# Reordering the issue of slabs, weight splits and state-space work around the first and second S5 drive

**Profiler page.** One profiled execution on the slowest core, in us unless ns is written; L12 is line 12 of the kernel. 1 busy time (PEld: TensorE's weight loads), 2 busy tenths in 40 slices (PEclk: granted clock), 3 DMA queues, 4 the chain that ended last, 5 costly groups with the idle time before them and its releaser, 6 DMA issues.

```text
span 1171.3 us, 18359 instructions
## 1 busy us (share of the span) xinstructions
PE 1114.7 (95%) x7620; PEld 914.5 (78%) x7620; DVE 782.5 (67%) x1255; ACT 597.8 (51%) x927; POOL 117.3 (10%) x122
## 2 busy tenths in 40 slices
PE   7898999998999999999998999999999799999997
PEld 5766878776888888888777787878878678888786
DVE  5747774758666776566666896887578868555643
ACT  6466623244555555357555764345672277345441
POOL 0304141510000000000000000012104400000000
PEclk9899999999999999999999999999999999999999
DMA  8433321113555555455423554555441245555551
GB/s 311 161 110 105 126 91 58 53 55 120 167 199 180 174 173 184 153 192 187 144 91 108 215 201 160 184 181 194 161 161 57 74 162 172 188 181 192 187 195 55
DMA packets 49668, 177.50 MB, mean 152 GB/s; under 512 B 5648, under 2 KB 6288, under 8 KB 49328
## 3 DMA queue, kind: packets, MB, share of 16 engines
q1 hardware_dynamic: 49584, 176.32, 45.0%
HBM read 175.25 MB, written 1.05 MB: 151 GB/s over the span
## 4 chain that ended last, share of the span: by engine, by line
PE 80%; DVE 11%; ACT 6%; issue 2%; POOL 1%; DMA 1%; SPq 0%; DVEq 0%; ACTq 0%
PE wps L2666 22%; PE wps L2668 21%; PE wps L2667 21%; PE tps L2655 5%; DVE wlo L1802 2%; ACT whi L1406 1%; PE tps L2896 1%; DVE arena L2026 1%; PE tps L2901 1%; PE wps L3110 1%; PE tps L2712 1%; DVE bt L2421 1%; PE tps L3076 1%; DMA x<-in_x 1%; PE tps L2873 1%
## 5 line engine op out<-in xcount | busy, mean ns | idle before, releaser
L1802 DVE TENSOR_TENSOR wlo<-raw,whi 128x1024 fp32r<-128x1024 f32 (+1 forms) x322 | 390.6, 1234 | 177.6 <-ACT whi L1406 176.5
L2666 PE MATMUL wps<-whi,a_hi 128*128 128x512 f32 (+1 forms) x1008 | 403.4, 400 | 9.0 <-DVE wlo L1802 3.8
L2668 PE MATMUL wps<-wlo,a_hi 128*128 128x512 f32 (+1 forms) x1008 | 393.5, 390 | 0.0
L2667 PE MATMUL wps<-whi,a_lo 128*128 128x512 f32 (+1 forms) x1008 | 393.4, 390 | 0.0
L1406 ACT ACTIVATE whi<-raw 128x1024 fp32r<-128x1024 f32 (+1 forms) x322 | 325.3, 1051 | 45.0 <-PE wps L2668 42.1
L2666 PEld LDWEIGHTS wps<-whi,a_hi 128*128 128x128 f32 x1008 | 191.1, 190 | 52.4 <-issue 8.3
L2668 PEld LDWEIGHTS wps<-wlo,a_hi 128*128 128x128 f32 x1008 | 190.8, 189 | 40.1
L2667 PEld LDWEIGHTS wps<-whi,a_lo 128*128 128x128 f32 x1008 | 191.4, 190 | 36.1
L2666 PE MATMUL wps<-whi,f_hi 128*128 128x512 f32 x264 | 104.8, 397 | 0.0
L2668 PE MATMUL wps<-wlo,f_hi 128*128 128x512 f32 x264 | 104.3, 395 | 0.0
L2667 PE MATMUL wps<-whi,f_lo 128*128 128x512 f32 x264 | 104.3, 395 | 0.0
(11 more groups left out here) (419 smaller groups left out, 1262.4 us busy)
## 6 DMA issues: line engine op xcount, KB each, us to landing
raw<-in_w_dn SPq DMA_DIRECT2D x22, 512.0 KB, 3.3
raw<-in_w_0dn SPq DMA_DIRECT2D x22, 512.0 KB, 3.2
raw<-in_w_1dn SPq DMA_DIRECT2D x22, 512.0 KB, 3.2
raw<-in_w_ua SPq DMA_DIRECT2D x20, 512.0 KB, 3.3
raw<-in_w_ub SPq DMA_DIRECT2D x20, 512.0 KB, 3.3
raw<-in_w_0ug SPq DMA_DIRECT2D x20, 512.0 KB, 3.4
raw<-in_w_0uu SPq DMA_DIRECT2D x20, 512.0 KB, 3.3
raw<-in_w_1ug SPq DMA_DIRECT2D x20, 512.0 KB, 3.3
```

What stands on the lines that cost most here:

```text
L1802: V.tensor_tensor(t.wlo[n % NR][:, 0:w], t.raw[n % NR][:, 0:w], t.whi[n % NH][:, 0:w].bitcast(F32), ALU.subtract).then_inc(m.done(s.dve_lo ...
L2666: T.matmul(o, xh, wh, start=first, stop=False)
L2667: T.matmul(o, xl, wh, start=False, stop=False)
L2668: mm = T.matmul(o, xh, wl, start=False, stop=last)
```

**Starting point.**

| | us |
|---|---|
| median of 3 runs | 1173.09 |
| lowest, highest | 1172.28, 1173.68 |
| profiled execution, its own time | 1173.09 |
| its span in the profile | 1171.3 |
| PE busy | 1114.7 (95%) |
| DVE busy | 782.5 (67%) |
| ACT busy | 597.8 (51%) |
| POOL busy | 117.3 (10%) |

**Computes.**

```python
def s5_mixer(h, w_in, log_dt, lam_re, lam_im, b_re, b_im, c_re, c_im, d_skip, w_glu, w_out):
    u = (h @ w_in).astype(f32)
    ...
    def step(carry, u_c):
        s_re, s_im = carry
        bu_re = jnp.einsum('gpc,bkgc->bkgp', bb_re, u_c)
        bu_im = jnp.einsum('gpc,bkgc->bkgp', bb_im, u_c)
        bu_re = bu_re.at[:, 0].add(a_re * s_re - a_im * s_im)
        bu_im = bu_im.at[:, 0].add(a_re * s_im + a_im * s_re)
        a_seq_re = jnp.broadcast_to(a_re, bu_re.shape)
        a_seq_im = jnp.broadcast_to(a_im, bu_im.shape)
        _, _, x_re, x_im = lax.associative_scan(
            _complex_linear_combine, (a_seq_re, a_seq_im, bu_re, bu_im), axis=1)
        y = (jnp.einsum('gcp,bkgp->bkgc', c_re, x_re)
             - jnp.einsum('gcp,bkgp->bkgc', c_im, x_im))
        return (x_re[:, -1], x_im[:, -1]), y
    ...
    y = y + d_skip.astype(f32) * u
    y = jax.nn.gelu(y).astype(h.dtype)
    y = y * jax.nn.sigmoid(y @ w_glu)
    return y @ w_out
```

**Change tried.** The table builder yields once more after its first piece. The first drive is issued after two slabs of `si1` instead of one, without the three extra splits that stood beside it. The third and fourth slab follow among the turns and the first scan. `s5_add` 2 stands ahead of the fourth slab and of the copies of `si1`. The second half's transposes (`heads_T`) stand ahead of the first near product, and the second near product directly behind the second drive, ahead of the first far product. Single splits, `turn` 4 and 5 and `s5_parts` 0 and 1 are placed among the scans and states. `split_to(1000)` splits until four slabs are split ahead of the one in use.

```diff
--- before.py
+++ after.py
@@ -985,6 +985,8 @@
                     emit("k_table", p // 2 - 1, k_bank[0].name)
                     k_bank[0].free = (("k_table", p // 2 - 1),)
                     k_bank[0].held = False
+            else:
+                yield
             yield
 
     us_ready = [[(("take", f"si{c}", j),) for c in range(2)] for j in range(2)]
@@ -1027,14 +1029,11 @@
             split_next()
 
     g = stream("si1", 8, main)
-    split_next()
-    split_next()
+    next(g)
     next(g)
     settle()
     drive(0)
     emit("c_power3")
-    split_next()
-    next(g)
     turn(0)
     emit("s5_add", 0)
     turn(1)
@@ -1042,39 +1041,41 @@
     next(g)
     turn(2)
     turn(3)
+    emit("s5_scan", 0)
+    emit("s5_add", 2)
+    next(g)
     banks = whole(g)
     for j in range(2):
         take("h", "si1", j, 512, 512, "Copy", banks[j])
-    emit("s5_scan", 0)
+    emit("s5_scan", 1)
+    u_t[1].extend(heads_T("h", "uT", 8, us_ready, kbs=[2, 3]))
     near(0, si_banks)
-    u_t[1].extend(heads_T("h", "uT", 8, us_ready, kbs=[2, 3]))
-    emit("s5_add", 2)
-    emit("s5_scan", 1)
     drive(1)
+    near(1, banks)
     emit("s5_add", 3)
     emit("s5_states", 0)
     emit("s5_scan", 2)
     emit("s5_states", 1)
+    split_next()
     emit("s5_scan", 3)
     emit("s5_states", 2)
-    emit("s5_states", 3)
     turn(4)
     emit("s5_add", 4)
+    emit("s5_states", 3)
     emit("s5_far", 0, [b.name for b in y_banks[0]])
-    near(1, banks)
     turn(5)
     emit("s5_add", 5)
+    split_next()
     turn(6)
     turn(7)
-    split_next()
-    parts(0)
-    parts(1)
     emit("s5_scan", 4)
     emit("s5_add", 6)
+    parts(0)
     emit("s5_scan", 5)
+    parts(1)
     emit("s5_add", 7)
     emit("s5_states", 4)
-    split_next()
+    split_to(1000)
     emit("s5_scan", 6)
     emit("s5_states", 5)
     sg = [stream("sg0", 8, main, banks=si_banks)]
```

**Outcome.** Slower: a run takes 0.56% more time than it did.

The changed kernel takes 1179.84 us (median of 4 runs, 1178.12 to 1181.05) against 1173.38 us for the kernel before in the same comparison. The ratio is 1.0056, with a 95% interval from 1.0043 to 1.0068: slower by about 6.5 us. The profiled execution of the changed kernel took 1177.7 us.

A forecast was written before the change was run, and what follows sets the result against it. VectorE was taken to bound the stretch from first drive to second far product. Terms 1.6 + 3.7 + 0.9 - 3.3 gave +2.9 us, less half a microsecond for GpSimd overlap: 1175.6 us, range 1171.0 to 1178.5.

The forecast's parts named there:

- VectorE bounds the stretch: From the first drive to the second far product: VectorE runs nearly without pause, and the product waits for its last state.
- Three more splits: Between the drive and the last state: five splits instead of two, at 1.22 us each, add 3.7 us.
- VectorE's wait for a high part: Fourth slab's split: waits for ScalarE's high part, queued behind the decay copy of scan 0, about 0.9 us.
- The later start: First drive: issued one 2.79 us slab later, less the 1.17 us wait removed, so VectorE's chain starts 1.6 us later.
- the gain inside the chain: VectorE's chain: the early decay copy removes a 2.62 us wait and probably 0.66 us before the second residue, 3.3 us off.
- The half microsecond taken off for overlap with GpSimd: VectorE beside GpSimd: GpSimd slows VectorE in the kernel before, so half a microsecond was taken off the sum.
- TensorE gets ahead of VectorE again before the last state: TensorE: waits longer for the si1 copies behind the decay copy, but is ahead of VectorE again before the last state.
- The way to 1170 us: Faster side: 3.3, 1.17 and 1.5 us of clock gained, less 2.79; chance 0.22 for faster by over 0.2%.

**Why the forecast of a slowdown was right and its size too small.**

The main cause is VectorE's chain of turns, scans, states and splits, which the second far product (the TensorE instructions that read the states of the second half) waits for. It starts 2.2 us later, because the drive (the TensorE instructions that feed the first turns) is issued one slab later, and it is 3.9 us longer, because three more splits (the cutting of a weight slab into a high and a low part) run inside it. The last state ends 80.09 us after the first transposes ahead of the `si0` products instead of 74.10 us, and the kernel is 6.5 us slower (1179.84 against 1173.38 us). With the drive alone put back behind one slab the last state came 2.9 us earlier and the kernel stood at 1.0014 of the time before instead of 1.0056; with the splits alone put back, 3.9 us earlier and 1.0015. With both put back the last state came 5.65 of the 5.99 us earlier.

Step by step, the forecast was 1175.6 us, with 1171.0 to 1178.5 us as range; the measured time lies above the range.

- That VectorE bounds the stretch was right. In the changed kernel the far product still waited 0.69 us for the last state. When ScalarE's order was changed so that TensorE no longer stood 4.12 us for the copies of `si1`, TensorE stood 4.80 us for VectorE's states instead, and the end of the stretch, the transposes of the glu step, moved by only 0.2 us in the trace. The times allow more, but do not show it: ratio 1.0034 against 1.0056, with intervals that overlap.
- Three more splits were put at 3.7 us, and VectorE's wait for a high part at 0.9 us. Both are about right: the wait was 0.91 us, and with the three splits back, which takes it away too, the last state came 3.9 us earlier. That VectorE was busy 3.69 us longer is in part chance: the splits make 3.1 us of it, other instructions that ran longer the rest.
- The later start was put at 1.6 us, a slab of 2.79 us less the 1.17 us wait of TensorE that the extra yield of the table builder was to save. It is 2.2 us. The slab costs about what was forecast: with the drive put back behind one slab, the drive started 2.88 us earlier. The yield did not save its 1.17 us. In the kernel with drive and splits both put back, only the yield differs from the kernel before up to the drive: the 1.17 us wait ahead of the first table build is gone there, a wait of 1.14 us for a copy of ScalarE stands ahead of the last one, and the drive starts 20.04 us after those transposes instead of 19.59 us. What the yield does where the splits are not early was not measured by itself.
- The step that failed is the gain inside the chain: the forecast took 3.3 us off the sum, for waits of 2.62 and 0.66 us that go. Both went, but a wait of 2.53 us came in their place. The forecast had not followed ScalarE's order around the first residue (the low part of the gelu output): the decay copy of `s5_add` 6, which waits for scan 4, stands ahead of it, and the 1.28 us table load for gelu stands behind that copy. The size of a wait was also taken as the size of its gain. The early decay copy alone, in the kernel before, took the 2.62 us wait out and brought the last state only 0.67 us earlier and no measurable time (ratio 0.9995). The swap that took the 2.53 us wait out of the changed kernel brought it 0.7 us earlier. In place of the 3.3 us gained the runs show a small loss: with only the drive and the splits put back, all the rest of the change left the last state 0.34 us later than in the kernel before. The terms for the start, the splits and the high part came to 6.2 us in the forecast and to 5.65 us in the run that undoes them, so the forecast is low mainly by this one step, and by the half microsecond below.
- Why the waits were worth so little shows in both traces: GpSimd had worked in VectorE's pause, and without the pause VectorE's next scan took 2.3 us instead of 1.2 us. The Trainium skill, on the page "SBUF — State Buffer", section "Who interferes with whom", says that a VectorE instruction with two inputs in SBUF contends with a GpSimd instruction that reads SBUF, because its second input comes through a read interface that the two share, and that one with at most one SBUF input, outside the two-port modes, does not. The traces agree: the scans and sums with both inputs in SBUF stretch, while the turns, with one input in PSUM, took 0.68 us beside GpSimd's sums as they did alone.
- The half microsecond taken off for overlap with GpSimd rested on no row, and nothing in the runs supports it.
- The forecast said that TensorE gets ahead of VectorE again before the last state. That was so in the changed kernel. Its clock fell to 0.50 (1.2 GHz) behind the 4.06 us wait ahead of `sg0` (the first products that read the residues), and that time too was hidden under VectorE's chain.
- The way to 1170 us, in which VectorE hides the moved splits in its waits, did not come about: VectorE was idle as long as before (3.72 against 3.55 us) and busy 3.69 us longer.

The late residue is the part that the single undoings hide. With drive and splits both back the last state was early, but the kernel was still at 1.0044: TensorE had waited 3.57 us for the residue, ran at 0.50 behind it, and became the last one ready. With the residue put ahead of the decay copy too, the stretch was 3.7 us shorter and the kernel at 1.0014, with 1 inside the interval. The intervals of the two ratios overlap (1.0021 to 1.0068 and 0.9996 to 1.0031), and each stretch is read from one execution, so the traces carry this reading more than the times do. What is left of the change (the extra yield, the early decay copy, the transposes and near products in their new order) is thus neither a gain nor a loss that was measured. Not settled is why three of ten executions of that last kernel ran near 1180 us at a lower mean clock, nor how much of the changed kernel's median comes from such drops: its stretch is 5.9 us longer in one profiled execution, which at 1177.7 us was among its fastest, and its median is 6.5 us higher.

**What to carry to other kernels.**

Before work is moved between engines that follow one list, walk through each engine's own order of that list, the minor ones too: a short copy that waits for the slow chain, placed ahead of an operand that another engine needs, makes that engine wait until the chain has got there (here TensorE stood 4.06 us). Work that stood in a bounding engine's slack costs nearly its full time once it is moved inside the chain (here 3.9 us for three splits and the wait that one of them brought), and so does whatever delays the chain's first input (2.9 us for a slab). A pause of VectorE in which GpSimd works is worth much less than its length (0.7 us of 2.5 and of 2.6 us here); look at both timelines before the pause is counted as a gain. When several undoings do not add up, look for the second engine that has become the last one ready.

**What the hardware showed.**

- A scan of 128x512 took 1.21 us alone and 2.29 or 2.30 us where GpSimd worked all through it; a two-input VectorE operation of the residue's size took 0.68 and 1.22 us. Of pauses of 2.53 and 2.62 us that were removed, 0.71 and 0.67 us were left as a gain at the last state.
- A table load on ScalarE took 1.28 us, and the next activation began 0.01 us behind it (918.93 + 1.28 and 920.22). The Trainium skill, on the page "ScalarE: Activation LUTs", section "What ACT_TABLE_LOAD costs", gives about 1283 ns for the load and about 1380 ns more for a drain; the load agrees, and no such drain is seen here.
- Most pauses of TensorE from 1.77 us (with the splits back) to 4.80 us (with the copies of `si1` first) were followed by a stretch at a granted clock of 0.50. One of 3.47 us ahead of the second far product, in the changed kernel with the first residue ahead of the decay copy, was not: its clock stood at 1.00 throughout the product. At which moment the clock fell and returned differed from one pause to the next.
